# Sums of squares by products with ones, Q written on its own lanes, and roots spread a step later

## The diff under test

Three things. The reductions into `x_sum` go; TensorE adds the squares itself, with one product with `ones` for every chunk and group of tokens, accumulated in PSUM. The high and low parts of Q are written where they stay for the heads whose lanes they are already on, and a DMA copies them to the other 64 lanes: two moves in place of four, issued before the loads of the K weights. The root of a tile's norm is spread by VectorE, turned by TensorE and copied by ScalarE about one step (attention unit) later than before, and the lists of the engines in the prologue are reordered to go with it.

```diff
@@ steps of the token rows' squares
 def square_step(X, b):
-    return (2 if X + 2 >= HALF else 3) if b else 0
+    if b == 0:
+        return 1 if X == NT - 3 else 0
+    return 2 if X + 2 >= HALF else 3
@@ SyncE
             load_x(NT - 1, 1)
-            load_w(W_K)
-            load_w(W_K + 1)
+            sp.wait_ge(q_split, 2)
+            for odd in range(2):
+                rs, other = slice(odd * HD, (odd + 1) * HD), slice((1 - odd) * HD, (2 - odd) * HD)
+                src, dst = (m["q_t"][some].rearrange("p (j o) a t -> p o j (a t)", o=2)[:, odd].bitcast(F32) for some in (rs, other))
+                sp.dma_start(dst, src).then_inc(q_moved, 16)
+            for w in range(W_K, W_K + 4):
+                load_w(w)
             load_x(NT - 1, 2)
             load_x(NT - 1, 3)
-            for w in range(W_K + 2, W_V):
+            for w in range(W_K + 4, W_END):
                 load_w(w)
...
-            sp.wait_ge(q_split, 1)
-            for odd in range(2):
-                for half in range(2):
-                    dst = m["q_t"][half * HD:(half + 1) * HD].rearrange("p (j o) a t -> p o j (a t)", o=2)[:, odd].bitcast(F32)
-                    sp.dma_start(dst, m["q_tmp"][odd * HD:(odd + 1) * HD].rearrange("p j a t -> p j (a t)")).then_inc(q_moved, 16)
-            for w in range(W_V, W_V + 4):
-                load_w(w)
             load_x(NT - 2, 0)
             load_x(NT - 2, 1)
-            for w in range(W_V + 4, W_END):
-                load_w(w)
             move_k(0)
-            move_k(1)
             load_x(NT - 2, 2)
             load_x(NT - 2, 3)
+            move_k(1)
             load_tokens(NT - 2, 0)
-            load_tokens(NT - 2, 1)
...
             load_x(NT - 3, 1)
+            load_tokens(NT - 2, 1)
             load_tokens(NT - 3, 0)
@@ GpSimd
             bring_carry(1)
-            inverse_rms(NT - 2)
...
+                if n == 0:
+                    inverse_rms(NT - 2)
@@ ScalarE
+                if n == 0:
+                    square_tokens(NT - 2, 1)
+                if X is not None and s == mean_step(X) + 2:
+                    keep_rms(X)
@@ VectorE
-            def sum_squares_x(X):
-                ...
-                dve.tensor_reduce(m["x_sum"][:, 0:x_width(X)], x_squares(X)[:].rearrange("p k t -> p t k"), AX_X, ALU.add).then_inc(x_summed, 1)
...
-            mean_tokens(NT - 2)
-            spread_rms(NT - 2)
...
-                if X is not None and s == mean_step(X) + 1:
-                    spread_rms(X)
+                if n == 1:
+                    spread_rms(NT - 2)
...
+                if n == 0:
+                    mean_tokens(NT - 2)
                 if X is not None and s == mean_step(X):
                     mean_tokens(X)
+                if X is not None and s == mean_step(X) + 1:
+                    spread_rms(X)
@@ TensorE
             def sum_x(X):
...
+                sq = x_squares(X)
+                groups = [(slice(2 * b, 2 * b + 2), P, b * P) for b in range(BPT)]
                 if X == X_OWN:
-                    for b in range(NBLK):
-                        pe.matmul(misc[0:FRONT, 4 + 2 * b:6 + 2 * b], m["x_sum"][:, b * PW:b * PW + FRONT], ones[:], start=True, stop=True)
-                for b in range(BPT):
-                    mm = pe.matmul(misc[:, 2 * b:2 * b + 2], m["x_sum"][:, cols[b]], ones[:], start=True, stop=True)
+                    groups = [(slice(2 * b, 2 * b + 2), P, b * PW + FRONT) for b in range(NBLK)]
+                    groups += [(slice(4 + 2 * b, 6 + 2 * b), FRONT, b * PW) for b in range(NBLK)]
+                for cols, w, t0 in groups:
+                    for k in range(KD):
+                        mm = pe.matmul(misc[0:w, cols], sq[:, k, t0:t0 + w], ones[:], start=k == 0, stop=k == KD - 1)
...
-                if n == 0:
+                if n == 1:
                     turn_rms(NT - 2)
                 X, s = x_step(n)
-                if X is not None and s == mean_step(X) + 1:
+                if X is not None and s == mean_step(X) + 2:
                     turn_rms(X)
```

More of the change, by code:

```diff
@@ L271, in memory @@
     assert last <= pre["wv_hi"]
-    t, _ = lay(nc, at["v_t1"], [("x_sq", [P, KD, TW], F32)])
+    t, _ = lay(nc, at["v_t1"], [("xp_sq", [P, KD, TW], F32)])
+    m.update(t)
+    t, _ = lay(nc, at["k_t1"], [("xk_sq", [P, KD, TW], F32)])
     m.update(t)
@@ L275, in memory @@
     m.update(t)
-    t, _ = lay(nc, pre["x_tok"], [("x_sum", [P, FIRSTW], F32)])
-    m.update(t)
-    t, last = lay(nc, at["keep"], [("w_raw", [P, WRING, NHB * HD], F32), ("q_tmp", [P, 4, 2, TOK], F32)])
+    t, last = lay(nc, at["keep"], [("w_raw", [P, WRING, NHB * HD], F32), ("q_tmp", [P, 4, TOK], F32)])
     m.update(t)
@@ L363, in build @@
         w_high, w_split = sem("w_high"), sem("w_split")
-        xhi_done, xlo_done, xsq_done, x_summed = (sem(n) for n in ("xhi_done", "xlo_done", "xsq_done", "x_summed"))
+        xhi_done, xlo_done, xsq_done = (sem(n) for n in ("xhi_done", "xlo_done", "xsq_done"))
         stat_done, mean_done, pow_done, spread_done, bc_done, rbc_done, own_done = (
@@ L424, in x_squares @@
         def x_squares(X):
-            return m["xo_sq"] if X == X_OWN else m["x_sq"]
+            return m["xo_sq"] if X == X_OWN else m["xp_sq"] if X == X_PREV else m["xk_sq"]
         def quarter(X, q):
@@ L568, in load_tokens @@
                     sp.wait_ge(tok_squared, i)
-                else:
-                    sp.wait_ge(stat_done, len(SQ_TILES))
                 sp.dma_start(m["x_tok"][:], io["x_tokens"][X, b]).then_inc(tok_loaded, 16)
@@ L599, in _ @@
                 load_w(w)
[L600 to L607, removed]
+            for half in range(2):
+                load_x(X_PREV, 2 * half)
+                load_x(X_PREV, 2 * half + 1)
+                load_w(W_CTX + 2 * half)
+                load_w(W_CTX + 2 * half + 1)
             sp.dma_start(m["inv_count"][:], io["inv_count"]).then_inc(count_loaded, 16)
@@ L610, in _ @@
             load_x(NT - 1, 1)
-            load_w(W_K)
-            load_w(W_K + 1)
+            sp.wait_ge(q_split, 2)
[5 more added lines that the diff above has]
+                load_w(w)
             load_x(NT - 1, 2)
             load_x(NT - 1, 3)
-            for w in range(W_K + 2, W_V):
+            for w in range(W_K + 4, W_END):
                 load_w(w)
             sp.dma_start(m["query_at"][:], io["query_at"]).then_inc(at_loaded, 16)
-            sp.dma_start(m["sgu_g"][:], io["sgu_g"].to_broadcast([P, 256])).then_inc(sgug_loaded, 16)
-            sp.wait_ge(q_split, 1)
-            for odd in range(2):
-                for half in range(2):
-                    dst = m["q_t"][half * HD:(half + 1) * HD].rearrange("p (j o) a t -> p o j (a t)", o=2)[:, odd].bitcast(F32)
-                    sp.dma_start(dst, m["q_tmp"][odd * HD:(odd + 1) * HD].rearrange("p j a t -> p j (a t)")).then_inc(q_moved, 16)
-            for w in range(W_V, W_V + 4):
-                load_w(w)
             load_x(NT - 2, 0)
             load_x(NT - 2, 1)
-            for w in range(W_V + 4, W_END):
-                load_w(w)
             move_k(0)
-            move_k(1)
             load_x(NT - 2, 2)
             load_x(NT - 2, 3)
+            move_k(1)
             load_tokens(NT - 2, 0)
-            load_tokens(NT - 2, 1)
+            sp.dma_start(m["sgu_g"][:], io["sgu_g"].to_broadcast([P, 256])).then_inc(sgug_loaded, 16)
             for n, src in (("g2", "g2"), ("g_mix", "g_mix"), ("g_final", "g_final"), ("conv", "conv"), ("pool_scale", "pool_scale")):
@@ L763, in bring_carry @@
                     pool.wait_ge(w_split, W_END)
-                    pool.wait_ge(q_moved, 64)
+                    pool.wait_ge(q_moved, 32)
                 if carry_from(n):
@@ L839, in _ @@
                 if q == 1:
+                    add_windows()
+                    subtract_token()
                     inverse_rms(X_PREV)
-            add_windows()
-            subtract_token()
             inverse_rms(NT - 1)
-            low_k(0)
             low_x(NT - 2, 0)
             low_x(NT - 2, 1)
-            low_k(1)
+            low_k(0)
             low_x(NT - 2, 2)
             low_x(NT - 2, 3)
+            low_k(1)
             bring_carry(0)
             bring_carry(1)
-            inverse_rms(NT - 2)
             for n in range(NU + AV_LAG):
@@ L927, in high_w @@
                     act.wait_ge(extra_done, NUP + 1)
-                    act.wait_ge(x_summed, 1)
                 if W_CTX <= w < W_K:
@@ L951, in square_x @@
                     act.wait_ge(q_done, 1)
-                if X == NT - 1:
-                    act.wait_ge(x_summed, 2)
                 act.activation(x_squares(X)[:, q * KQ:(q + 1) * KQ], x_raw(X, q), ACT.Square).then_inc(xsq_done, 1)
@@ L982, in high_v @@
                 act.wait_ge(pow_done, X_OWN - T + 1)
-                if T == NT - 1:
-                    act.wait_ge(x_summed, len(SQ_TILES))
                 if T == NT - 2:
@@ L998, in gates @@
                     act.wait_ge(w_split, W_END)
```

(121 more changed lines are left out.)

## The program it belongs to

```python
h = rmsnorm(x, norm1_g)            # x: (1, 2048, 1024); x * rsqrt(mean(x*x) + 1e-6) * g
proj = h @ w_in                    # columns: gMLP u, v (256 + 256), q, k, v (3 x 512), pool p (256)
q, k, v = split(...)               # 8 heads x 64
y_b = stick_breaking_attention(q, k, v)   # causal, sigmoid gates with a running product from the diagonal back
y_a = chunked_sgu(a_in); y_c = causal_pool_mixer(p_in)
x = x + rmsnorm_per_head([y_a, y_b, y_c]) @ w_o
x = x + conv_gated_ffn(rmsnorm(x), ...)   # 1024 -> 2 x 2816, width-3 causal conv, SiLU gate, -> 1024
return rmsnorm(x, final_g)
```

## The kernel as it stood

| | us |
|---|---|
| median of 3 runs | 650.1 (649.35 to 658.23) |
| the profiled execution's own time | 647.5 |
| its span on the slowest core (core 0) | 645.7 |
| spans of the eight cores | 634.6 to 645.7 |
| busy: TensorE, weight load, VectorE, ScalarE, GpSimd | 575.0, 542.0, 391.2, 315.4, 295.4 |

### Profiler output for the unedited kernel

One profiled execution on the slowest core, in us unless ns is written; L12 is line 12 of the kernel. 1 busy time (PEld: TensorE's weight loads), 2 busy tenths in 40 slices (PEclk: granted clock), 3 DMA queues, 4 the chain that ended last, 5 costly groups with the idle time before them and its releaser, 6 DMA issues.

```text
span 645.7 us, 11181 instructions; the slowest of 8 cores (634.6 to 645.7 us)
## 1 busy us (share of the span) xinstructions
PE 575.0 (89%) x4164; PEld 542.0 (84%) x4164; DVE 391.2 (61%) x674; ACT 315.4 (49%) x593; POOL 295.4 (46%) x315
## 2 busy tenths in 40 slices
PE   6786963979999998889699979999899999999995
PEld 6786843969897987879589878799799999999995
DVE  3646542365564656469757799777666776664442
ACT  5456144444453544435543466455576666644441
POOL 3235431251323233434635555947498898810000
PEclk8898887889999999879989999799999999999998
DMA  7634865261515152420411331355287575405511
GB/s 191 191 115 150 180 190 154 65 168 37 131 67 131 66 130 66 116 65 22 111 34 25 75 131 34 99 209 201 98 262 254 161 257 172 160 7 190 212 43 66
DMA packets 37734, 81.27 MB, mean 126 GB/s; under 512 B 6832, under 2 KB 15408, under 8 KB 37552
## 3 DMA queue, kind: packets, MB, share of 16 engines
q1 hardware_dynamic: 37680, 80.55, 41.8%
HBM read 68.45 MB, written 1.05 MB: 108 GB/s over the span
## 4 chain that ended last, share of the span: by engine, by line
PE 39%; issue 21%; POOL 13%; DMA 9%; DVE 7%; ACT 6%; SPq 3%; POOLq 0%; DVEq 0%; ACTq 0%
POOL gate L781 6%; PE turned L190 5%; PE turned L192 5%; PE turned L191 5%; PE proj L190 4%; PE proj L191 4%; PE proj L192 4%; DMA w_raw<-in_w_first 4%; DMA x_tok<-in_x_tokens 3%; PE z L190 2%; SPq L591 2%; PE z L192 2%; PE z L191 2%; POOL x_lo L745 2%; POOL keep L769 1%
## 5 line engine op out<-in xcount | busy, mean ns | idle before, releaser
L190 PE MATMUL proj<-x_hi,wk_hi 128*128 128x256 f32 x256 | 76.9, 301 | 4.6 <-DVE wk_lo L1254 4.6
L899 POOL TENSOR_TENSOR up_lo<-up_raw,up_hi 128x1024 fp32r<-128x1024 f32 x28 | 68.2, 2445 | 20.6 <-ACT up_hi L1169 20.3
L191 PE MATMUL proj<-x_lo,wk_hi 128*128 128x256 f32 x256 | 75.0, 293 | 0.0
L192 PE MATMUL proj<-x_hi,wk_lo 128*128 128x256 f32 x256 | 74.8, 292 | 0.0
L745 POOL TENSOR_TENSOR x_lo<-x_raw,x_hi 128x512 fp32r<-128x512 f32 x36 | 47.3, 1317 | 51.5 <-ACT x_hi L947 51.5
L1004 ACT ACTIVATE keep<-z 128x512 f32<-128x512 f32 (+1 forms) x56 | 31.6, 564 | 77.5 <-PE z L1777 67.4
L1325 DVE TENSOR_TENSOR_SCAN keep<-keep,here 128x256 f32<-128x256 f32 x64 | 54.4, 870 | 12.1 <-ACT keep L1004 10.7
L190 PEld LDWEIGHTS proj<-x_hi,wk_hi 128*128 128x128 f32 x256 | 51.6, 202 | 5.0 <-DVE wk_lo L1254 4.9
L757 POOL TENSOR_TENSOR k_tmp<-k_tmp 128x512 fp32r<-128x512 f32 x16 | 20.6, 1289 | 72.9 <-ACT k_tmp L977 72.9
L191 PEld LDWEIGHTS proj<-x_lo,wk_hi 128*128 128x128 f32 x256 | 51.6, 202 | 0.0
L192 PEld LDWEIGHTS proj<-x_hi,wk_lo 128*128 128x128 f32 x256 | 51.6, 201 | 0.0
(11 more groups left out here) (314 smaller groups left out, 1920.3 us busy)
## 6 DMA issues: line engine op xcount, KB each, us to landing
up_raw<-in_w_up SPq DMA_DIRECT2D x30, 512.0 KB, 4.5
wd_raw<-in_w_down SPq DMA_DIRECT2D x16, 704.0 KB, 5.4
w_raw<-in_w_first SPq DMA_DIRECT2D x36, 256.0 KB, 4.5
x_raw<-in_x_tiles SPq DMA_DIRECT2D x32, 256.0 KB, 2.8
k_t<-k_tmp SPq DMA_DIRECT2D x64, 128.0 KB, 2.4
x_tok<-in_x_tokens SPq DMA_DIRECT2D x14, 512.0 KB, 4.0
up_raw_more<-in_w_up SPq DMA_DIRECT2D x14, 512.0 KB, 4.4
wo_raw<-in_w_o SPq DMA_DIRECT2D x8, 512.0 KB, 3.9
```

The source lines that it names most:

```text
L190: pe.matmul(out, sh, mh, start=first and i == 0, stop=False)
L191: pe.matmul(out, sh, ml, start=False, stop=False)
L192: mm = pe.matmul(out, sl, mh, start=False, stop=last and i == n - 1)
L899: pool.tensor_tensor(m["up_lo"][:, i % 4], up_raw(i).rearrange("p (k f) -> p k f", k=KD), m["up_hi"][:, i % 4].bitcast(F32), ALU.subtract) ...
```

## A guess before measuring

Up to the first attention unit TensorE was taken to wait for weights whose low parts VectorE makes late, and for spread roots. Gains of 5 + 8 = 13, less 1, gave 12 us: 638 us, range 630 to 647.

## Timing with the edit

The edit saved 1.1% of the run time.

The changed kernel took 641.9 us (median of 4 runs, 640.4 to 643.3) against 649.7 us of the kernel before (648.5 to 658.2) on the same chip: a ratio of 0.9885, interval 0.9849 to 0.9922, that is 1.2% or 7.9 us faster. The profiled execution took 640.36 us, its span on the slowest core (core 3) is 638.6 us; the spans of the eight cores lie between 627.2 and 638.6 us, 635.0 in the mean against 640.8. The ratio is taken over fast runs alone, without the slow one of 658.2 us.

The account below looks back on a forecast made before the run.

Parts of the forecast that it names:

- What the prologue saves reaches the end: Prologue: TensorE is nearly always busy from about 120 us, so savings last; earlier V weights and K bring 5 us.
- Eight us of waiting for the roots come back: TensorE's two waits for spread roots, 14.1 us: roots one step later let tile 6 be projected meanwhile, gaining 8 us.
- Less 1 us for work moved inside the units: First attention units: moves of ScalarE and VectorE work inside them cost 1 us of the gain.
- The strongest way to the other side: Products at the lower clock on TensorE's path, 22.6 us not 12; late spread stops VectorE's scans; about 656 us.

## Looking back

### Why the prediction was right in size and wrong in most of its reasons

The forecast was 638 us, 12 faster, in a range of 630 to 647; measured were 641.9, 7.9 faster. The main cause of the measured gain is the later root of the norms, and in the end that of the two tiles with nine units each (tiles 7 to 4 are worked off in five attention units, tiles 3 to 0 in nine): with the root of these two tiles alone made a step later, the kernel before went from 659.1 to 653.0 us, ratio 0.9893, where the whole change gave 0.9885. The rest of the change cancels: a lead of 5.8 us at unit 5, where tile 6 begins, and a loss of 7.3 us in the three tiles behind it. That the time fell inside the range is in part luck: the 7.4 us won at the two late tiles stand in no term of the forecast, and they make up for 5 us that the prologue was to bring and did not.

**What the prologue saves reaches the end: wrong.** The prediction took 11.8 us of reductions off VectorE, put 12 us of products on TensorE, expected some 10 of 13.8 us of TensorE's waits for weights to go, and kept 5 us of gain from earlier weights and an earlier K. The sizes held: the reductions are gone, the products take 12.84 us, the waits fell to 0.5 us, and TensorE was through with the projections 7.7 us earlier. But the first scores need K of tile 7, and K isn't ready when TensorE has projected it: it is scaled by its root on VectorE, split into high and low parts on ScalarE and GpSimd, and brought to its place by two groups of DMA moves, the second of which waits for the first because they share a buffer. TensorE's part of K itself ended no earlier (78.3 us, 77.2 before, mean over the cores); the 7.7 us were won behind it, with the V weights. The chain that ended last, after the change (start us, us, what):

```profile
87.90 1.70 POOL k_tmp L750
89.62 0.60 SPq L591
...
92.27 2.81 DMA x_raw<-in_x_tiles
95.10 0.64 ACT x_hi L940
95.81 1.77 POOL x_lo L738 x2
97.58 0.69 issue
98.28 1.28 POOL k_tmp L750
99.57 0.60 SPq L591
```

and before:

```profile
87.94 1.32 POOL k_tmp L757
89.28 0.60 SPq L591
...
95.62 1.28 POOL k_tmp L757
96.92 0.59 SPq L591
```

The first moves (SPq) were issued at 89.28 us and the second at 96.92; after, it is 89.62 and 99.57. Nothing is earlier (the second half's low part ended at 98.1 us, 94.0 before, mean over the cores), and the second stands behind tile 6's activations (x_hi, x_lo), whose load is now ahead of it in the queue and whose parts are ahead of it in the lists of ScalarE and GpSimd. So the saved time turned into TensorE's wait of 12.0 us for K. With the roots of tiles 6 to 0 put back where they were, the rest of the change alone ran 661.9 us against 659.1. With a buffer of its own for the second half of K, and its parts made ahead of those activations, the first scores came 4.5 us earlier and the last unit of the attention 3.7; with the order of the parts alone, 3.0 and 3.4.

The first half of K stands behind something else, which the change made itself. TensorE turns the root of tile 7 later than before, behind the first products of V, and ScalarE has the copy of that root ahead of most of V's high parts in its list. ScalarE's timeline, before and after:

```profile
79.01 0.39 ACT L972 ACTIVATE rstd_bc<-misc 128x256 f32<-128x256 f32 x1 [8.25 <-PE misc L1757]
82.44 2.05 ACT L937 ACTIVATE wv_hi<-w_raw,g 128x512 fp32r<-128x512 f32 x3 [3.05 <-DMA w_raw<-in_w_first]
```

```profile
81.73 0.38 ACT L963 ACTIVATE rstd_bc<-misc 128x256 f32<-128x256 f32 x1 [15.85 <-PE misc L1742]
82.01 2.55 ACT L930 ACTIVATE wv_hi<-w_raw,g 128x512 fp32r<-128x512 f32 x4
```

Before, the high parts waited for the load of V's weights; after, the weights were there and ScalarE stood 15.85 us for the root, which it copies at 79.9 us in place of 75.8 (mean over the cores). VectorE scales K only behind six of V's low parts (four before), so the first half was scaled at 83.6 us, as before (83.7); its low part, now behind two of tile 6's activations in GpSimd's list, ended at 87.8 (86.4). No run moved the root of tile 7 alone, so what its place costs stays open.

**Eight us of waiting for the roots come back: right.** The prediction looked at TensorE's two waits for spread roots in the first 150 us, 14.1 us, and counted 8 of them; 9.7 went. From the first scores to unit 5 the changed kernel takes 38.3 us in place of 48.2 (mean over the cores), 9.9 less, since TensorE projects tile 6 while the token rows come in. But the first scores start 4.1 us later, so 5.8 are left at unit 5. With the roots of tiles 6 to 0 put back this stretch took 45.4 us, so some 7 of the 9.9 are the later root's.

**Less 1 us for work moved inside the units: mis-sized.** It is a loss of 7.3 us in tiles of five units and a gain of 7.4 in tiles of nine, because the same step has another neighbour in each. In a tile of five units the root was ready in time: VectorE spread it as the first thing of a unit. Now the spread is the last thing of that unit, behind a wait for ScalarE, V's low parts, the attention's and an addition, and TensorE, which turns it a unit later, has run ahead to it. TensorE's timeline, before and after, at the root of tile 3:

```profile
204.54 0.44 PE L1757 MATMUL misc<-ident,spread 128*128 128x128 f32 x2 [1.38 <-DVE spread L1283]
204.73 0.48 PE L190 MATMUL proj<-wv_hi,x_hi 128*128 128x512 f32 x1
```

```profile
206.68 0.69 PE L1742 MATMUL misc<-ident,spread 128*128 128x128 f32 x2 [2.56 <-DVE spread L1269]
207.02 0.77 PE L192 MATMUL proj<-wv_hi,x_hi 128*128 128x512 f32 x1
```

VectorE's timeline after the change shows what stands ahead of the spread:

```profile
204.06 0.75 DVE L1283 SCALAR_TENSOR_TENSOR v_t<-proj,rcol,v_t 128x512 fp32r<-128x512 f32 x1 [0.76 <-ACT v_t L978]
204.73 0.68 DVE L1328 TENSOR_TENSOR att<-turned,att 128x512 fp32r<-128x512 f32 x1
205.33 0.41 DVE L1356 TENSOR_TENSOR y_sb<-y_sb,y_acc 128x260 f32<-128x260 f32 x1
205.66 0.97 DVE L1269 COPY spread<-rcol 128x256 f32<-128x256 f32 x1
```

In the mean over the cores the waits of these three tiles went from 0.8, 0.8 and 0.7 us to 2.55 each, 5.4 us more in all, and each tile takes 2.2 to 2.8 us longer, 7.3 in all. The rest fits the clock: behind 11 of these 24 waits (three tiles, eight cores) the products ran at the lower clock for a while, before the change behind none. With these three roots put back, units 5 to 20 took 95.2 us again, as before the change (94.9), not 102.2, and the kernel 648.1 us against 659.1.

In a tile of nine units GpSimd also weighs the gates, and the root's power waited behind that weighing. VectorE then stopped at the spread, at the head of its list, and TensorE with it. Before, the timelines of GpSimd (weighing, then power), VectorE and TensorE at the root of tile 1:

```profile
274.41 1.18 POOL L781 TENSOR_TENSOR gate<-keep,gate 128x512 f32<-128x512 f32 x1
...
275.67 0.70 POOL L751 TENSOR_TENSOR rcol<-meansq,minus_half 128x2 f32<-128x2 f32 x1
```

```profile
276.40 0.29 DVE L1283 COPY spread<-rcol 128x256 f32<-128x256 f32 x1 [2.04 <-POOL rcol L751]
```

```profile
276.75 0.69 PE L1757 MATMUL misc<-ident,spread 128*128 128x128 f32 x2 [4.50 <-DVE spread L1283]
```

and TensorE's after:

```profile
278.13 0.44 PE L1742 MATMUL misc<-ident,spread 128*128 128x128 f32 x2 [1.89 <-DVE spread L1269]
```

Here a step later pays: TensorE does the next scores in the meantime, and the stretches from unit 20 to 27 and from 27 to 36 take 4.2 and 3.2 us less. The prediction read the two waits of the first 150 us and took the later ones, 12.9 of the 27.0 us in the whole span, for nothing.

**The strongest way to the other side** named the products at the lower clock, 22.6 us, and a late spread that stops VectorE. The products cost 12.84 us, at a granted clock of 0.71 to 1.00. A late spread did cost, in three tiles, but by TensorE's wait.

### What to carry to other kernels

Before an engine's waits are taken off, look for the next thing that the work behind them needs: here K's own path through four engines and two groups of moves got no shorter, so the 7.7 us that TensorE gained became one wait. A step that is put later in every stage alike is worth something else in each; read the wait at that step stage by stage, and put it later only where it ends last (here, of seven places, the first two won 5.8 us together with the prologue, the next three lost 7.3 and the last two won 7.4). And the place in an engine's list counts as much as the step: the same spread at the head of a unit's list or at its end, with the turn a unit behind it, lengthened TensorE's wait by 1.8 us a tile.

### What the runs showed of the hardware

A short stand of TensorE can cost twice: once as a wait, and once more where the lower clock follows it. Windows of the changed kernel (core 3) around the wait of 2.56 us (window and its length us; busy us and instructions of TensorE, its weight loads, VectorE, ScalarE, GpSimd; granted clock, DMA share, GB/s):

```profile
200.00:204.00 4.00, 4.00 (x25) 3.38 (x22) 2.58 (x5) 2.29 (x6) 0.99 (x3) 1.00 0.75 170
204.00:207.00 3.00, 0.44 (x4) 0.32 (x3) 2.94 (x5) 2.73 (x8) 1.26 (x1) 0.86 0.00 0
207.00:209.50 2.50, 2.50 (x8) 2.01 (x7) 2.47 (x6) 0.38 (x1) 0.31 (x2) 0.50 0.57 126
209.50:213.00 3.50, 3.50 (x25) 2.98 (x24) 0.14 (x1) 0.00 (x0) 0.00 (x0) 0.99 0.36 139
```

and of the kernel before (core 0) around its wait of 1.38 us at the same place:

```profile
202.90:204.60 1.70, 0.32 (x4) 0.08 (x3) 0.58 (x3) 1.25 (x4) 0.70 (x1) 1.00 0.96 198
204.60:208.00 3.40, 3.40 (x18) 2.90 (x19) 2.21 (x4) 0.00 (x0) 0.30 (x2) 1.00 0.45 111
```

The granted clock is 0.50, the lower of the two levels (1.2 GHz), for the 2.5 us behind the longer stand, and stays at 1.00 behind the shorter. The length of the stand alone does not decide it: of the 24 stands of 2.55 us at the roots of tiles 4, 3 and 2 on eight cores, the lower clock followed 11, and the full clock stayed behind 13. It also followed 2 of the 16 stands of 1.88 to 2.10 us in the two later tiles, and none of the 24 stands at the first three places before the change, 0.6 to 1.4 us long. The Trainium skill, page "TensorE: Matmul & The Clock Gate", Part 1, says that the lower clock is the state of rest and that activity releases it; these rows agree.
